# Ten more convolution taps by accumulating transfer, each transfer issued in two halves of the columns

## The diff under test

The transfers of a product are issued as two, one for each half of the 1024 columns, with a semaphore for each half, and a half waits only for the same half of the transfer before it. ScalarE and VectorE wait for both halves. ADD_TAPS goes from 36 to 46 in sum, so the VectorE taps of the six tiles go from 26, 20, 20, 22, 20, 24 to 24, 18, 18, 20, 19, 23, and the transfers from 30 to 80 of half the size. Places given as shares move with the number of VectorE taps.

```diff
-ADD_TAPS = [5, 7, 7, 7, 7, 3]
+ADD_TAPS = [7, 9, 9, 9, 8, 4]
...
-        def wait_added(eng, n):
+        def wait_added(eng, n, parts=(0, 1)):
             for k in range(2):
                 if n + 1 - k >= 2:
-                    eng.wait_ge(sem(f"tap_added{k}"), 16 * ((n + 1 - k) // 2))
+                    for h in parts:
+                        eng.wait_ge(sem(f"tap_added{k}{h}"), 16 * ((n + 1 - k) // 2))
...
                     pool.wait_ge(sem("tap_ready"), PROD_BEFORE[c] + k + 2)
-                    if k >= 1:
-                        wait_added(pool, i)
-                    pool.dma_start(added(c), product(i), accum_op=ALU.add).then_inc(sem(f"tap_added{i % 2}"), 16)
+                    for h in range(2):
+                        q = slice(h * 512, (h + 1) * 512)
+                        if k >= 1:
+                            wait_added(pool, i, (h,))
+                        pool.dma_start(added(c)[:, q], product(i)[:, q], accum_op=ALU.add).then_inc(sem(f"tap_added{i % 2}{h}"), 16)
```

## The computation

```python
def conformer_conv(u, conv_w, ln_g, ln_b):
    a, gate = jnp.split(u, 2, axis=-1)
    c = a * jax.nn.sigmoid(gate)
    c = lax.conv_general_dilated(
        c, conv_w.astype(c.dtype)[:, None, :], window_strides=(1,),
        padding=[(CONV_WIDTH - 1, 0)], dimension_numbers=("NWC", "WIO", "NWC"),
        feature_group_count=CONV_CH)
    c = layer_norm(c, ln_g, ln_b)
    return jax.nn.silu(c)
...
        if l < N_A_LAYERS:
            u = h @ w_in_a[l]
            glu_in, q_mem = u[..., :2 * CONV_CH], u[..., 2 * CONV_CH:]
            mixed = conformer_conv(glu_in, conv_w[l], conv_ln_g[l], conv_ln_b[l])
...
        mem_out = memory_attention(q_mem, mk, mv, mem_q_norm_g[l])
        x = x + jnp.concatenate([mixed.astype(x.dtype), mem_out.astype(x.dtype)], axis=-1) @ w_out
```

## Where the time went without the edit

| | before |
|---|---|
| median of the timed runs | 1438.14 us |
| profiled execution, its own time | 1435.99 us |
| span of its profile | 1434.3 us |
| granted TensorE clock, mean | 0.927 of full |
| TensorE matmul busy | 1209.0 us (84%) |
| VectorE busy | 885.0 us (62%) |
| ScalarE busy | 625.1 us (44%) |
| GpSimd busy | 232.4 us (16%) |
| accumulating transfers | 30 of 512 KB, median issue to landing 4.5 us |

### Profiler output for the unedited kernel

The page is one execution under the profiler, slowest core; times in us unless marked ns, Lnnn a source line. Parts: engine busy times, 40 slices in busy tenths (PEclk is TensorE's granted clock), DMA queues, the critical chain, the costliest instruction groups (busy, mean ns, idle before and its releaser), DMA issues.

```text
span 1434.3 us, 20567 instructions
## 1 busy us (share of the span) xinstructions
PE 1209.0 (84%) x7857; PEld 1022.0 (71%) x7857; DVE 885.0 (62%) x1566; ACT 625.1 (44%) x1106; POOL 232.4 (16%) x175
## 2 busy tenths in 40 slices
PE   3899997978599947999929999978999993999990
PEld 2776785645299936888818999955878982888870
DVE  3659869959543465777757432343874447577765
ACT  4434223444621234666636323255672142566650
POOL 1001101100000004666400000000000001466320
PEclk9889998989899968999969999999999996999995
DMA  8315634520060137999956201000005132899968
GB/s 296 89 32 120 137 81 103 103 44 1 15 235 16 70 95 275 396 375 368 333 206 234 75 30 44 1 1 0 1 1 191 45 132 90 299 382 379 375 222 351
DMA packets 94937, 223.96 MB, mean 156 GB/s; under 512 B 25174, under 2 KB 56920, under 8 KB 84857
## 3 DMA queue, kind: packets, MB, share of 16 engines
q1 hardware_dynamic: 57312, 158.35, 30.6%
q0 software_dynamic: 22176, 49.32, 12.1%
q10 hardware_dynamic: 15352, 14.98, 3.0%
HBM read 189.04 MB, written 49.28 MB: 166 GB/s over the span
## 4 chain that ended last, share of the span: by engine, by line
PE 70%; DVE 12%; DMA 7%; issue 6%; ACT 5%; ACTq 0%; SPq 0%; DVEq 0%; POOLq 0%
PE PS L1530 8%; PE PS L1531 8%; PE PS L1532 8%; PE PS L1699 6%; PE PS L1687 4%; PE PS L1688 4%; PE PS L1689 4%; PE PS L1668 3%; PE PS L1782 3%; PE PS L1784 3%; PE PS L1783 3%; PE PS L1760 3%; DMA wraw<-in_moe_w_in 2%; PE PS L1507 2%; PE PS L1868 2%
## 5 line engine op out<-in xcount | busy, mean ns | idle before, releaser
L1530 PE MATMUL PS<-whi,hth_a 128*128 128x256 f32 x768 | 220.4, 287 | 15.9 <-DVE htl_a L1437 12.6
L1532 PE MATMUL PS<-whi,htl_a 128*128 128x256 f32 x768 | 218.6, 285 | 0.0
L1531 PE MATMUL PS<-wlo,hth_a 128*128 128x256 f32 x768 | 218.5, 285 | 0.0
L554 POOL DMA_INDIRECT xg<-hn,idx x62 | 64.6, 1042 | 837.7 <-DVE idx L1224 722.0
L1020 DVE TENSOR_TENSOR wlo<-wraw,whi 128x2048 fp32r<-128x2048 f32 (+1 forms) x81 | 182.5, 2256 | 16.6 <-ACT whi L605 16.6
L605 ACT ACTIVATE whi<-wraw 128x2048 fp32r<-128x2048 f32 (+1 forms) x81 | 152.2, 1883 | 89.2 <-PE PS L1532 56.8
L1530 PEld LDWEIGHTS PS<-whi,hth_a 128*128 128x128 f32 x768 | 147.3, 192 | 17.1 <-DVE htl_a L1437 13.5
L1687 PE MATMUL PS<-whi,xth 128*128 128x256 f32 x496 | 146.7, 296 | 2.9 <-ACT xth L645 2.9
L561 POOL DMA_INDIRECT ybuf<-ysb,idx x62 | 136.4, 2200 | 66.4 <-DVE ysb L1251 27.4
L1531 PEld LDWEIGHTS PS<-wlo,hth_a 128*128 128x128 f32 x768 | 146.7, 191 | 0.2 <-issue 0.2
L1532 PEld LDWEIGHTS PS<-whi,htl_a 128*128 128x128 f32 x768 | 146.2, 190 | 0.0
(11 more groups left out here) (271 smaller groups left out, 2608.5 us busy)
## 6 DMA issues: line engine op xcount, KB each, us to landing
wraw<-in_moe_w_in SPq DMA_DIRECT2D x62, 1024.0 KB, 9.0
dn<-in_moe_w_down SPq DMA_DIRECT2D x32, 512.0 KB, 10.0
hb<-in_moe_w_down SPq DMA_DIRECT2D x30, 512.0 KB, 10.4
cv<-hb POOLq DMA_DIRECT2D x28, 512.0 KB, 4.5
X<-in_x SPq DMA_DIRECT2D x16, 512.0 KB, 10.5
hn<-hb ACTq DMA_DIRECT2D x16, 512.0 KB, 2.7
yg<-ybuf SPq DMA_DIRECT2D x8, 1024.0 KB, 11.8
wraw<-in_w_in_a SPq DMA_DIRECT2D x12, 512.0 KB, 5.4
```

The lines of the kernel that those rows point to most:

```text
L1530: pe.matmul(o, hi(k)[:, tok], whi(n)[:, ws], start=k == 0, stop=False)
L1531: pe.matmul(o, hi(k)[:, tok], wlo(n)[:, ws], start=False, stop=False)
L1532: ins = pe.matmul(o, lo(k)[:, tok], whi(n)[:, ws], start=False, stop=k == nk - 1)
```

## On the chip

Run time stayed within half a per cent, up by 0.45%.

The changed kernel takes 1445.69 us (median of 20 runs, 1441.74 to 1451.32), the kernel before 1439.69 us in the same comparison (20 runs, 1436.58 to 1444.36). The ratio is 1.0045, with a 95% interval of 1.0035 to 1.0055: 6 us slower. Its profiled execution took 1441.74 us, with a span of 1440.0 us.

The account below looks back on a forecast made before the run. TensorE and its GLU products were taken to pace the convolution's first half, then ScalarE's landing waits and a full VectorE. Query heads 4.5 us later minus 1.2 us for one tap gave 3.3 us slower: 1441.5 us, range 1434 to 1450.

Parts of the forecast that it names:

- Direction and place: Whole kernel: 3.3 us slower, 1441.5 us, from ScalarE's landing waits delaying the query heads at the end of the convolution.
- The largest chance, 0.44: Whole kernel: chance 0.44 that the time stays within 0.3% of the kernel before.
- where 0.40 stood: Whole kernel: chance 0.40 that it is slower by over 0.3%.
- The gap of TensorE: Tile 3: later memory query norm fills TensorE's 8.91 us gap, yet tile 5's inputs come only about 1 us earlier.
- The delay of the head copies: ScalarE before the query heads: about two further landings put them 4 to 5 us later.
- The estimate of 4.2 us: ScalarE's wait for a landing: halves in flight together shorten it to 4.2 us from 4.56.
- The saving that reaches the end: VectorE, full after the query heads: only one tap of tile 5 is gone, 1.2 us.
- The strongest way to the other side: Halves land in about 3 us, ScalarE is never held: some 6 us faster, 1432 us; faster by over 0.3%: 0.16.

Follow-up runs that it names:

- A kernel with 60 such transfers: The changed kernel with ADD_TAPS as before the change, each transfer still in two halves: 1446.88 us, ratio 1.0055 to the kernel before.
- the kernel with 76 halves: The changed kernel with the added products of tiles 4 and 5 alone taken back, 38 additions in halves: 1440.75 us, ratio 1.0004 to the kernel before.

## Afterwards

### Why the prediction was right, and which term was too small

**Direction and place: right.** The forecast was 1441.5 us with a range of 1434 to 1450, 3.3 us slower than before, and it put the loss in ScalarE's waits for landings between the last sigmoid and the copies of the memory query heads. The kernel took 1445.69 us for 1439.69, ratio 1.0045 [1.0035, 1.0055]: 6 us slower, nearly twice the forecast. The largest chance, 0.44, stood on a change within 0.3%, and the measured one is beyond it, where 0.40 stood. Of the 4.2 us between 1441.5 and 1445.69, 1.55 are the median before, 1438.14 us in three runs and 1439.69 in twenty. The main cause: the products written for the two last channel tiles stand ahead of the head copies in ScalarE's order, and each waits for the landing of the one two before it. The copies began at 298.70 instead of 291.62 us although the last sigmoid started at the same time (283.91 and 283.99 us). With only the one more product of tile 4 and the one of tile 5 taken back, the ratio to the kernel before was 1.0004 [0.9988, 1.0021]: two products of ten carry the loss, as far as that interval tells. With the copies moved ahead of tile 5's products and nothing else changed, the time fell to 1436.28 us against 1439.32 for the kernel before, so the start of the copies does set the time. But the same move in the kernel before gains nearly as much (ratio 0.9935 [0.9902, 0.9967]): it helps both kernels and does not take away what the moved taps cost, still about 0.4%, as ScalarE's products and waits then hold the first exponential 7.2 us longer instead of the copies.

**The gap of TensorE: right.** It was said that the later place of the memory query norm fills TensorE's wait of 8.91 us in tile 3, but that VectorE still owes the norm, so that tile 5's inputs come only about 1 us earlier. The wait became 1.53 us, and the next tile's grew from 1.53 to 10.79 us. Tile 5's last input half came at 284.61 instead of 284.69 us, in a stage that began 1.1 us later: 1.2 us gained.

**The delay of the head copies: under-sized.** The forecast was 4 to 5 us later, from about two further landings, each somewhat shortened. It was 7.1 us. This is the term of the sum that was too small. The forecast had ScalarE stand 4.56 us for the one landing before the change; that is the time from the transfer's issue to ScalarE's release, and ScalarE itself stood 2.86 us. After the change it stood three times, 7.73 us in sum. Two things were missing from the sum. The two more products themselves cost ScalarE about 1.05 us each in the chain, 2.1 us that the sum left out. And the landing that ScalarE waits for first is not shortened by the split: the first half of a product was issued at 285.83 us and ScalarE was released at 290.78, 4.95 us later, where a whole transfer was issued at 285.92 and released it at 290.56, 4.64 us later. What the split shortens is the repeat, as one half is issued while the other is in flight (GpSimd issued the halves of the next addition at 289.70 and 291.21 us): the next release came 3.91 us later, where the whole additions repeat every 5.03 us (0.86 us to issue and 4.17 us of wait in GpSimd's timeline before). The estimate of 4.2 us lay between 3.91 and 4.95, where neither was.

The Trainium skill, DMA: Bandwidth & Descriptors, Anatomy of one DMA — SWDGE (gpsimd) path, puts a transfer from GpSimd at about 2.0 us fixed and the rest by bytes at 436 GB/s; an estimate from that page is 3.2 us for 512 KB and 2.6 us for 256 KB. The trace has medians of 4.5 and 3.5 us from issue to landing: longer than the page's, and agreeing that halving the bytes is far from halving the time.

**The saving that reaches the end: half of what was counted.** One tap of tile 5, 1.2 us, was counted. From the second maximum to the LayerNorm it was 58.23 us (373.56 - 315.33) instead of 58.87 (367.47 - 308.60), 0.6 us saved. With these sizes the sum is 7.1 - 0.6 = 6.5 us for the stage's end, which moved by 6.1 us (367.47 to 373.56 us); the remaining 0.4 us was regained between the head copies and the second maximum (16.63 instead of 16.98 us). From the LayerNorm to the end nothing changed, 1066.4 and 1066.8 us.

**Not foreseen, and without cost here.** ScalarE also came late with a weight copy, for which VectorE waited 11.35 instead of 1.83 us. VectorE had 11.55 us of idle time ahead of tile 3's input; 5.62 us were left. With the same counts and whole transfers this slack was used up and the kernel took 1459.18 us, ratio 1.0132 [1.0110, 1.0153]. So at these counts the split was worth about 12.5 us by the ratios (1.0132 and 1.0045), and the counts were still too high. With the old counts the split alone cost 0.55% (ratio 1.0055 [1.0035, 1.0075]), most of it at a slow gather further on that the changed kernel does not have.

**The strongest way to the other side** had halves landing in about 3 us and ScalarE never held. They land after 3.5 us in the median, and ScalarE was held three times.

### What to carry to other kernels

When work is moved from a busy engine to a pipeline of several engines, look for who waits inside the pipeline: here 11.7 us of VectorE's work went, and one in-order engine with a two-buffer wait held the next stage back 7.1 us. Put the short step that a next stage needs ahead of the steps that may wait, before tuning how many of these there are: in the kernel before, that move alone gave a ratio of 0.9935 [0.9902, 0.9967], and with the ten moved taps on top it was 0.9976. Splitting a transfer into parts shortens the repeat of a dependent chain (5.03 to 3.91 us), and not the first landing (4.64 and 4.95 us).

### What the runs showed of the hardware

Halves of 256 KB landed in 3.5 us in the median and whole transfers of 512 KB in 4.5 us, while GpSimd spent about 0.86 us on the issue of either, so a split doubles the issue time. From the pages of the changed kernel:

```profile
L553 POOL DMA_DIRECT2D cv<-hb x74 | 64.6, 921 | 220.2 <-ACT hb L829 148.8
...
cv<-hb POOLq DMA_DIRECT2D x74, 256.0 KB, 3.5
```

A kernel with 60 such transfers had its first gather of expert rows, 248 us after the last of them, take 2.65 instead of 1.11 us to issue, and the first three gathers landed after 10.4 instead of 4.3 us in the median; the expert weights were loading at the same time in both. With 80 GpSimd instructions put ahead the issue took 2.65 us again, and with 76 or 80 transfers it took 1.11 us. TensorE waited 12.20 instead of 5.38 us for the first gather, which is most of the 0.55% by which that kernel was slower than the one before. Its profile also has a lower granted clock in one stretch (0.77 from 355 to 370 us, where the kernel before had 1.00), but so has that of the kernel with 76 halves, whose median was that of the kernel before. Why the gather is slow at just that count is open.
